# A one-core decoder step: three heads in flight in prompt attention, the second norm between output products, and a last sum shared by TensorE and VectorE

**Trace summary.** The page is one execution under the profiler, slowest core; times in us unless marked ns, Lnnn a source line. Parts: engine busy times, 40 slices in busy tenths (PEclk is TensorE's granted clock), DMA queues, the critical chain, the costliest instruction groups (busy, mean ns, idle before and its releaser), DMA issues.

```text
span 2165.3 us, 32937 instructions
## 1 busy us (share of the span) xinstructions
PE 1832.9 (85%) x12181; PEld 1230.7 (57%) x12181; DVE 661.5 (31%) x1269; ACT 394.7 (18%) x913; POOL 328.9 (15%) x545
## 2 busy tenths in 40 slices
PE   4899987788885798999799997898999999999930
PEld 0677632577762455555577744666666666666610
DVE  2321038244326434444010023551111111111137
ACT  1111033111102223333100002101111111111110
POOL 3000000333300200333000000001222222222200
PEclk9799988788756589999899997879999999999965
DMA  9012136000002403998702031017999999999955
GB/s 307 21 59 87 40 127 219 18 2 2 18 5 66 170 16 126 320 325 289 272 1 78 1 131 69 0 46 293 394 378 388 374 376 389 392 388 385 381 219 172
DMA packets 124183, 397.48 MB, mean 184 GB/s; under 512 B 29730, under 2 KB 31780, under 8 KB 102313
## 3 DMA queue, kind: packets, MB, share of 16 engines
q1 hardware_dynamic: 98794, 333.52, 40.9%
q0 software_dynamic: 25280, 62.46, 8.3%
HBM read 382.16 MB, written 36.54 MB: 193 GB/s over the span
## 4 chain that ended last, share of the span: by engine, by line
PE 68%; DVE 12%; DMA 11%; ACT 3%; issue 3%; SPq 1%; POOL 1%; ACTq 0%; DVEq 0%; POOLq 0%
PE psum L2355 11%; PE psum L2240 9%; PE psum L1771 9%; DMA arena<-in_w_exp_up 8%; PE psum L2252 3%; PE psum L2360 3%; PE psum L2385 3%; PE psum L2129 2%; DVE arena L1694 2%; PE psum L1791 2%; PE psum L2183 2%; PE psum L2391 2%; PE psum L2145 1%; PE psum L2095 1%; PE psum L2147 1%
## 5 line engine op out<-in xcount | busy, mean ns | idle before, releaser
L2355 PE MATMUL psum<-arena 128*128 128x256 f32 x1024 | 231.3, 383 | 7.6 <-DMA arena<-in_w_exp_up 6.5
L2355 PEld LDWEIGHTS psum<-arena 128*128 128x128 f32 x1024 | 192.5, 190 | 58.1 <-issue 29.9
L2240 PE MATMUL psum<-arena 128*128 128x288 f32 x768 | 191.3, 412 | 15.1 <-DMA arena<-in_w_in 10.8
L1771 PE MATMUL psum<-arena 128*128 128x292 f32 (+1 forms) x736 | 185.1, 413 | 0.3 <-ACT arena L784 0.3
L2240 PEld LDWEIGHTS psum<-arena 128*128 128x128 f32 x768 | 147.8, 193 | 58.4 <-issue 15.7
L1771 PEld LDWEIGHTS psum<-arena 128*128 128x128 f32 (+1 forms) x736 | 137.8, 188 | 47.5 <-issue 5.5
L665 POOL TENSOR_TENSOR arena<-arena 64x256 f32<-64x256 f32 x102 | 74.6, 732 | 498.3 <-DVE arena L1278 430.4
L1655 DVE TENSOR_TENSOR arena<-arena,psum 128x256 f32<-128x256 f32 x64 | 22.8, 356 | 333.1 <-ACT arena L1062 333.1
L2360 PE MATMUL psum<-arena 128*64 128x256 f32 x1024 | 117.7, 379 | 2.1 <-issue 0.9
L2385 PE MATMUL psum<-arena 128*128 128x512 f32 x256 | 115.2, 592 | 0.0
L2360 PEld LDWEIGHTS psum<-arena 128*64 128x64 f32 x1024 | 83.8, 134 | 46.2 <-issue 24.3
(11 more groups left out here) (478 smaller groups left out, 2687.7 us busy)
## 6 DMA issues: line engine op xcount, KB each, us to landing
arena<-in_w_exp_gate SPq DMA_DIRECT2D x64, 1024.0 KB
arena<-in_w_exp_up SPq DMA_DIRECT2D x64, 1024.0 KB
arena<-in_w_exp_down SPq DMA_DIRECT2D x64, 1024.0 KB
arena<-in_cache_v POOLq DMA_DIRECT2D x128, 256.0 KB, 5.6
arena<-in_cache_k SPq DMA_DIRECT2D x128, 256.0 KB, 5.4
arena<-in_w_ada SPq DMA_DIRECT2D x12, 2048.0 KB, 22.0
arena<-in_w_in SPq DMA_DIRECT2D x10, 2048.0 KB, 8.7
arena<-ykD SPq DMA_DIRECT2D x4, 3072.0 KB, 12.0
```

Source lines behind the costliest of these rows:

```text
L1771: ins = pe.matmul(psum[0:M, banks[k], 0:NCOL // 2], w[:, c, :], hT[:, c, NCOL // 2 * k:NCOL // 2 * (k + 1)], start=(c == 0), stop=(c == DC ...
L2240: ins = pe.matmul(psum[:, b0 + half, 0:NT // 2], w[:, a, col], src[:, a, NT // 2 * half:NT // 2 * (half + 1)], start=(a == 0), stop=(a == ...
L2355: ins = pe.matmul(psum[:, 2, EFF * k:EFF * k + EFF], hgT[0][:, c, :], wgu[0][:, k, c, :], start=(c == 0), stop=(c == DC - 1))
```

**Starting point.**

- median of three executions: 2168.36 us
- profiled execution, its own time: 2167.02 us
- its span: 2165.3 us
- PE busy: 1832.9 us (85%)
- DVE, ACT, POOL busy: 661.5, 394.7, 328.9 us
- mean granted clock of TensorE: 0.891
- chain that ended last: PE 68%, DVE 12%, DMA 11%, issue 3%

**Reference program.**

```
# prompt attention, 8 heads of 64, query tiles of 128 rows, with forget terms
s = q.k * scale + cum[q] - cum[k];  s = -inf above the diagonal
o = softmax(s) @ v

# after the branches
x  = x + g1 * (merged @ w_out)
h2 = rmsnorm(x, norm2_g) * (1 + sc2) + sh2
scores = sigmoid(h2 @ w_router)          # 64 experts, top 6 of 4 of 8 groups
routed = sum over the row's 6 experts of wsel * expert(h2)
x  = x + g2 * (routed + shared(h2))
y  = rmsnorm(x, normf_g)
```

**Change tried.** Three places are rewritten; the arithmetic is the same but for the order of some sums.

1. *Prompt attention.* Scores, maxima and exponentials have three buffers instead of two; PE computes the scores of head j + 2 before it transposes head j. VectorE takes the maximum of head j + 1, and ScalarE its exponentials, before they go on with head j. The three side jobs on VectorE are cut in pieces, one after each of the heads 2 to 9, 14 to 21 and 22 to 25.
2. *Second norm and router.* The second half of the output product is interleaved: after the product of tile i, PE makes the router's scores of tile i − 2 and the transposes of tile i − 1. Squares, row scale and h2 are made per tile. The ring of products has three banks. The router's weights have a place of their own and are loaded earlier, and so are the gates g2 and the final gain (ahead of the shared down-projection's weights).
3. *Last stage.* VectorE first applies the gate to the shared expert's output and adds it to x. Then, for the sample tile first and the four prompt tiles after it, in halves of 512 columns, PE adds four of the six results (two for the sample tile) by matmuls with diagonal matrices of the weights, which ScalarE writes (`mix`), and VectorE adds the other two (four), applies the gate and adds to x. The results have three buffers; the last tile is loaded in halves. The stores come after all loads.

```diff
-            for j in range(NTP * H):
+            def row_exponents(j):
                 kw = 128 * (j // H + 1)
                 act.wait_ge(at_mx, j + 1)
...
+            row_exponents(0)
+            for j in range(NTP * H):
+                if j + 1 < NTP * H:
+                    row_exponents(j + 1)
+                turned_probs(j)
...
+            row_maximum(0)
             for j in range(NTP * H):
...
+                if j + 1 < NTP * H:
+                    row_maximum(j + 1)
                 dve.wait_ge(at_ex, j + 1)
...
-                if j == 8:
-                    past_cumulate()
...
+                if 2 <= j < 10:
+                    past_cumulate(j - 2)
+                if 14 <= j < 22:
+                    past_reverse(j - 14)
+                if 22 <= j < 26:
+                    past_queries(j - 22)
...
             scores(0)
+            scores(1)
             for j in range(NTP * H):
-                if j + 1 < NTP * H:
-                    scores(j + 1)
+                if j + 2 < NTP * H:
+                    scores(j + 2)
```

ScalarE's part of the second norm, and PE's:

```diff
+            for i in range(NTT):
+                r = tile_rows(i)
+                act.wait_ge(x1_done, NTT + i + 1)
+                done(act.activation(h2[0:r, i, :], x1[0:r, i, :], ACT.Square, accum_out=ss[0:r, i:i + 1]), sq1)
+                if i >= 1:
+                    turned_h2(i - 1)
+                act.wait_ge(ms1, 1 + i + 1)
+                act.activation(rstd[0:r, i:i + 1], rstd[0:r, i:i + 1], ACT.Sqrt).then_inc(sqrt1, 1)
+            turned_h2(NTT - 1)
...
+            for q in range(NTT):
+                project_out(q)
+            for i in range(NTT):
+                project_out(NTT + i)
+                if i >= 2:
+                    router(i - 2)
+                if i >= 1:
+                    turn_h2(i - 1)
+            router(NTT - 2)
+            turn_h2(NTT - 1)
+            router(NTT - 1)
```

SP's order of loads ahead of the second norm, and the last stage on ScalarE, VectorE and PE:

```diff
+            load(w_rt, t['w_router'].rearrange("(p c) n -> p c n", c=DC), brf_landed)
             weights(22)
...
+            weights(25)
+            weights(26)
+            load(g2b[:, 0, :], modD[0:1, 5 * D:6 * D].broadcast_to([128, D]), x_landed)
...
+            load(nfb, t['normf_g'].rearrange("(a n) -> a n", a=1).broadcast_to([128, D]), x_landed)
+            weights(27)
...
+            for q, i in enumerate(yk_order):
+                for k in range(2 if q == 0 else 4):
+                    ins = act.activation(mix[q][:, k, :], ident, ACT.Copy, scale=wsel[:, i, k:k + 1])
+                ins.then_inc(mix_ready, 1)
...
+            for i in yk_order:
                 r, kind = tile_rows(i), i // NTP
...
+                then(dve.tensor_tensor(h2[0:r, i, :], h2[0:r, i, :], g2b[0:r, kind, :], ALU.mult))
+                then(dve.tensor_tensor(x1[0:r, i, :], x1[0:r, i, :], h2[0:r, i, :], ALU.add))
...
+                else:
+                    dve.wait_ge(sum_ps, 2 * q + half + 1)
+                    then(dve.scalar_tensor_tensor(acc, y[0:r, 4, c], wsel[0:r, i, 4:5], summed, ALU.mult, ALU.add))
+                    then(dve.scalar_tensor_tensor(acc, y[0:r, 5, c], wsel[0:r, i, 5:6], acc, ALU.mult, ALU.add))
+                then(dve.tensor_tensor(acc, acc, g2b[0:r, kind, c], ALU.mult))
                 done(dve.tensor_tensor(x, x, acc, ALU.add), x1_done)
...
+            for q in range(NTT):
+                weighted(q, 0)
+                if q >= 1:
+                    normed(q - 1)
+                weighted(q, 1)
+            normed(NTT - 1)
...
+                for half in range(2):
+                    n, landed, v = yk_of(q, half)
+                    pe.wait_ge(landed, v)
+                    if q >= 2:
+                        pe.wait_ge(x1_done, 10 + 2 * (q - 2) + half + 1)
+                    on_pe = 2 if q == 0 else 4
+                    for k in range(on_pe):
+                        ins = pe.matmul(psum[0:r, 2 * (q % 2) + half, :], mix[q][0:r, k, 0:r], ykb[n][0:r, k, 512 * half:512 * half + 512],
+                                        start=(k == 0), stop=(k == on_pe - 1))
+                    ins.then_inc(sum_ps, 1)
```

307 lines of the change are left out of this document (163 added, 144 removed).

**Estimate beforehand.** TensorE, the busiest engine, was taken to lose path time to waits and low clock, with VectorE the chain in the last stage; −16 − 16.5 − 22 = −54.5 from the median 2168.4 gave 2114 us, range 2101 to 2134.

**Effect.** The kernel now needs 2.8% less time.

| | before | after |
|---|---|---|
| median, us | 2170.7 (2162.6 to 2174.3, 4 runs) | 2108.6 (2105.7 to 2114.9, 4 runs) |
| ratio, 95% interval | 1 | 0.9723 [0.9686, 0.976] |
| the profiled execution, us (span) | 2167.0 (2165.3) | 2109.5 (2107.8) |
| TensorE's mean granted clock | 0.891 | 0.909 |

What follows compares the result with a forecast made beforehand.

Steps and rivals of the forecast that it cites:

- Where TensorE is kept waiting is time on the path: Attention, second norm and last stage: TensorE's waits there, and its clock afterwards, count as kernel time; together −54.5 us.
- Attention, −16 (bounds −9 to −24): Prompt attention: two-ahead scores, earlier maxima and cut side jobs remove TensorE's waits; sum −16.8 us, taken as −16.
- 8 × 3.9: Attention's eight heads 512 wide: 3.9 us of TensorE work each at the high clock, 31.2 us in all.
- Half at each clock: Attention's eight heads 256 wide: half at the low and half at the high clock, 8 × 3.2 = 25.6 us.
- attention finds the high clock from its first heads: Rival in attention: 128-wide heads take 1.4 us, 10 us less, and 256-wide heads 8 less; 2096 us, chance 5%.
- Second norm, −16.5 (bounds −10 to −19): Second norm: scaling, transposes and router overlap the output products; routing starts at 1346.4 against 1363.8, −17.4 us, taken as −16.5.
- The shift is kept: Behind the second norm: expert weights asked for in order, expert loop's work the same, further change forecast 0 us.
- Last stage, −22: Last stage: 18 of 30 weighted additions become TensorE matmuls, with gate and additions under the gathers; −22.4 us, taken as −22.
- counted as covered: Last stage: TensorE's low clock, 13.8 us a tile over VectorE's 8.4, returns to high within one group of matmuls.
- The rival of the low clock: Rival in the last stage: TensorE stays low, four tiles of 13.8 us, about −6 instead of −22; 2130 us, chance 12%.
- The shift of the second norm is given back: Rival: router waits each tile for ScalarE's copies and table, TensorE low; norm −10, attention −10, 2126 us, chance 12%.
- the slower case: Rival: TensorE stays at the low clock through all of attention and the last stage; +21, 2189 us, chance 3%.

Runs made afterwards that it cites:

- c_only: The last stage's part alone on the kernel before: last stage 69.3 us, median 2152.3 us, ratio 0.9927.
- third group: The unaltered full change and two kernels adding unread products to it, run beside the kernel before, whose median there was 2168.2 us.
- a_whole: Attention's part alone on the kernel before, but with VectorE's side jobs left whole: attention 99.1 us, median 2144.5 us, ratio 0.9902.
- a_two: Kernel before with only VectorE's side jobs cut in pieces, two heads in flight: attention 114.5 us, median 2153.2 us, ratio 0.9946.
- warm_attn: Full change plus 21 unread products ahead of attention's first transpose and 5 before the shared expert: attention 85.6 us, median 2098.9 us, ratio 0.967.
- b_only: The second norm's part alone on the kernel before: output product to routing 89.8 us, median 2149.1 us, ratio 0.9919.
- c_pe0: Last stage's part alone on the kernel before, but all six products on VectorE: last stage 90.8 us, median 2167.5 us, ratio 1.0004.
- a_only: Attention's part alone on the kernel before, three heads in flight and side jobs in pieces: attention 98.5 us, median 2144.5 us, ratio 0.9904.
- warm_all: Full change plus unread products: 13 in attention, 5 before the shared expert, 20 before the last stage's first rows: median 2105.1 us, ratio 0.9702.
- warm_last: Full change plus 5 unread products before the shared expert and 30 before the last stage's first rows: last stage 70.6 us, median 2103.8 us.
- after_again: The full change unaltered, run again beside the kernel before: attention 98.5 us, median 2107.7 us, ratio 0.9715.

**Why the prediction was right, and where not.**

1. **Where TensorE is kept waiting is time on the path.** Right in all three places; each part alone gives its own stretch (98.5, 89.8, 69.3). The times of the three (−21.4, −16.7, −14.1) sum to −52.2, and the full change gave −60.6 in the third group. c_only's four executions spread over 12 us, so the difference of 8 is uncertain.

2. **Attention, −16 (bounds −9 to −24), measured −25.7.** The mechanism held (no wait of PE left, clock 0.5 in the first third, 1.0 after) and the size was off, past the bound. From the first transpose to the end the prediction counted 120.5 us before and 103.7 after; the traces have 121.5 (712.1 to 833.6) and 95.9 (718.2 to 814.1). The mis-sized term is 8 × 3.9 for the heads 512 wide: by the transposes, they and the end took 24.9 us (789.2 to 814.1), 7.3 less than the 32.2 of the sum. The sum charged all 32 heads their scores behind the first transpose, but with three heads in flight the first three heads' scores lie ahead of it, and the last heads have none left to do; at 512 wide a head's scores are 2.2 us (805.74 to 807.98), 6.7 for three. The 256-wide heads took 22.1 instead of 25.6, the 128-wide 1.9 more than forecast, the 384-wide 1.1 more. "Half at each clock" was nearly right: by the starts of their scores the eight 256-wide heads took 24.6, four of them low. Of what earned it, the prediction had the pieces and the third head together; a_whole shows that the third head, with its order of work, suffices, and a_two that pieces alone bring 9.8.

3. **The rival "attention finds the high clock from its first heads" (2096, 5%)** did not happen, and was possible: warm_attn does just that, at 2098.9. The trace of before, 22 busy us at 0.50, was read as "heads 128 wide don't reach it", and no run contradicts that: wherever the stage began at 0.50, the clock rose only 31 to 45 us in, when the heads were already 256 wide. What the prediction missed is that they keep the high clock if they find it (1.53 us a head in warm_attn). The Trainium skill, page "TensorE: Matmul & The Clock Gate", section "What's actually happening", says that activity releases the throttle; in warm_attn it does, within the products ahead of the stage (0.58 between 694 and 700, 1.00 from 700), while with the heads alone 28.79 busy us of 31.49 in the kernel after did not.

4. **Second norm, −16.5 (bounds −10 to −19), measured −21.0.** The last product's end moved by +7.2 (69.6 to 76.8 us from the first product's start), not +8.9, and from there to routing took 12.5, not 14.5. Both terms were a little too large: the stall at the first transposes was 0.55 us (0.9), a router between two products added 1.7 us (2.2) and a set of transposes 1.1 (1.2), and the last h2 came 6.7 us after its product (8.1). The forecast also took 16.5 where its sum gave 17.4.

5. **"The shift is kept": wrong by 4.6.** The failed step is that nothing behind the norm would notice. The shared expert started at 0.50 before as well, but right behind 15.8 us of router matmuls without a pause, and the clock rose 1.3 us into its first product. Now TensorE pauses 0.94, 0.89, 0.48 and 2.01 us around two short routers, its clock falls at 1317, and it rises only 5.4 us into the product. That product alone is 2.0 us longer; the other 2.6 come later in the stretch, and no run sorts them one by one. b_only repeats the loss, and the three kernels with five unread products there take it away. The prediction had allowed "1 to 2 us less" if PE fell to the low clock, but only up to routing.

6. **Last stage, −22, measured −21.3.** It needs the sharing (c_pe0). The compensating errors are small: the first rows came 14.8 us after the last copy instead of 16.3, and the low clock, "counted as covered", cost VectorE 3.1 us of waits. The rival of the low clock (2130) did not come: 11 us were low at the first tiles and 3 at the last half tile, and 13.8 us a tile never arose. The section "HAM oscillation — how this bites in real kernels" of the same page of the Trainium skill speaks of bursts that start cold after a wait for DMA. The kernel after shows two such: the first tile begins at 0.50 after 14.97 us without work, and the last half tile after a wait of 5.32 us. Between the two TensorE worked without a pause, since the rows of each next tile were there in time, and it has 1.6 us to spare in each tile (6.9 against VectorE's 8.5).

7. **The other rivals.** "The shift of the second norm is given back" (2126) holds for 4.6 us, and behind the norm, not in it; the slower case (2189) wanted the 384-wide heads at 0.50, and TensorE was at 1.00 from the fifth of the 256-wide ones on (747.24).

8. **+6.3 at the start** is chance, as 705.6 to 716.3 in the 13 executions shows. Without it the profiled execution would have shown some −64 us of span; the ratios of the medians (0.9723, 0.9715) say −60 to −62.

**What to carry to other kernels.**

When an engine alternates with others in a loop, first take a pair of steps apart at the clock where it will run: the short waits in every second head, with the later rise of the clock, kept a_two 16.0 us above a_only, while taking the visible stalls of over 2 us and the clock that they cost out of the middle of the stage had brought 9.8. Where a change closes one gap, look at what TensorE finds right behind the moved work; the clock that it arrives with is part of the next stage's price. Before a long stage of short matmuls that follows a pause, products that nobody reads are worth a try, but look in the trace whether the clock holds: those that ended 8.8 us before the first transpose were worth nothing (warm_all), a pause of 1.01 us behind them left the clock high in warm_attn, and one of 0.99 us in warm_last did not save it.

**What was not expected of the hardware.**

- The same instructions run a whole stage at 0.50 or at 1.00 depending on what came before: attention's narrow heads were 2.71 us each after an idle stretch and 1.53 after continuous products, with PE busy nearly all the time in both.
- With three heads in flight the clock rose 31 to 32 us into attention in four executions (a_only, a_whole, after, after_again) and 45 us into it in two (warm_all, warm_last), with the same order of the heads; what tells the two apart is open. After a fall at 757 in the kernel before it was back 17 us later.
- The clock can fall while TensorE is at work again. It fell after waits of 2.46 us (at 757, before) and 2.65 us (at 829, before, and at 817, a_two), each time within about 1 us of the work's return; 3.2 us into a pause in warm_all; and in warm_last at 2058.3, 2.5 us into the work behind a pause of 0.99 us. A single wait of 1.01 us (warm_attn) and waits of up to 1.28 us in every second head (a_two) left it at 1.00.
- The router's 15.82 us of matmuls without a pause before, with 64 columns each, ran at 0.50 to the end, and so did 42 us of attention in warm_last (719 to 761).
- A VectorE operation of 512 columns took 0.78 us and one of 1024 took 1.32 in the same place of the sum: cutting one in halves costs 0.24 us.
